# Row sums of the attention exponentials: from accumulators on ACT to one DVE reduction per four heads

## The chip, the cores and the metric

The kernel runs on one core of a Trainium2 chip. The metric is the time of one execution on the device in microseconds; for the kernel before it is the median of three runs. An engine is named as in the profile: PE (TensorE, matmuls; PEld its weight loads), DVE (VectorE), ACT (ScalarE), POOL (GpSimd) and SP (SyncE, which issues most of the transfers).

## What is computed

The kernel is one layer of a decoder on a prompt of 2048 rows by 1024 and a sample batch of 32 rows. A mixer has two groups of heads: a gated delta rule (4 heads of 128) and sliding-window attention with a learned sink per head (8 query heads of 64, 2 key heads, window 128). Then come an output projection and a squared-ReLU MLP. The change touches the attention of the prompt:

```python
s = einsum('...qhgd,...khd->...hgqk', q, k) * (HEAD_DIM_B ** -0.5)
s = where(mask, s, -inf)
m = maximum(max(s, axis=-1, keepdims=True), sk)            # sk: the sink logit of the head
p = exp(s - m)
p = p / (sum(p, axis=-1, keepdims=True) + exp(sk - m))
o = einsum('...hgqk,...khd->...qhgd', p, v)
```

Queries are taken in 16 tiles of 128 rows, and each tile sees 256 keys (its own block and the one before it).

## The kernel before

The program is a sequence of stages, each a block in which all engines have their own instruction list, with a barrier of all engines behind it (`m.clear_sems()`): prologue, projection, mixer (line 1102), sample_mixer, out_projection and mlp. What makes the mixer longer is therefore added to the whole.

The mixer goes through a plan written by hand (`slots()`, line 1090) of 22 slots. Every engine walks the same plan, and its order within a slot is fixed in its loop at the end of its block (lines 1461, 1600, 1848 and 1915; SP's at 1274). A slot holds up to five kinds of work: the main step of delta tile t, the preparation of the main step of tile t+1 ("mp"), up to two "preps" of decayed Gram matrices, attention tile n, and on DVE a part of the inversion of triangular blocks (`invert`). Attention tiles 0 to 3 lie in slots 0, 2, 4 and 5, ahead of the first main step; tiles 4 to 15 lie beside main steps 0 to 11. Main steps 0 to 3 also carry two preps each, main steps 4 to 6 each a part of an inversion, and main steps 12 to 15 have no attention. In slots 0 and 2 there are two preps, in slot 4 a whole inversion, in slot 5 the first mp.

An attention tile is done in two halves of four heads. For each half:

- PE computes the scores into PSUM (`scores`, lines 1427 to 1439); it waits for `s_ex`, the exponentials of the half before, since both halves use the same banks.
- DVE takes the maxima (`maxes`, lines 1819 to 1833: a reduction of 128x1024 at line 1825, two small operations, and the sink less the maximum).
- ACT takes the exponentials (`exps`, lines 1573 to 1586): four ACTIVATE of 128x256 at line 1581, with the sums of the rows from the engine's accumulator into `dn`, then one small exponential of the sink term at line 1586 (`s_es_`).
- DVE normalizes (`probs`, lines 1835 to 1846): sum plus sink term (1842), reciprocal (1844), and the product over 128x1024 (1846, `s_pr`).
- PE transposes the probabilities (`turn_probs`, line 1450), two quarters per half, ACT reads each (`read_probs`, 1592), and after the fourth PE multiplies by v (`attn_out`, 1457).

The order of DVE in a slot with main step and attention is: `less_v` (1786), `maxes(n, 0)` (1825), a prep, `state` (1795), a prep, `probs(n, 0)`, `scale_k` (1758), `scale_qk` (1766), `out_norm` (1801), `maxes(n, 1)`, `out_scale` (1809), `place_z32` (1773 to 1775), `probs(n, 1)`, `out_gate` (1816, `s_oa`), `place_z64` (1779), a part of `invert` (1714 to 1740). The order of ACT is: `read_v` (1571), a prep's `decay` (1524), `read_u` (1559), `exps(n, 0)`, a `decay`, `square_o` (1565), `scale_v` (1538), `exp_g` (1531), `exps(n, 1)`, `read_y32` (1546), `read_probs` twice, `read_y64` (1553), `read_probs` twice, `read_attn` (1598). PE's order is: `against_state` (1385), `attn_v` (1424), `scores(n, 0)` (1437), `new_v` (1393), a prep (1319), `out_state` (1403, 1404, 1408), a prep, `turn` (1330), `scores(n, 1)`, `level_y32` (1350), the first quarter of `turn_probs`, `level_z32` (1359), the second, `level_y64` (1368), `turn_out` (1415), the third, `level_z64` (1375), the fourth, `attn_out`.

SP waits for `s_oa` of main step t-1 (line 1252) before it issues the loads of the slot of main step t: z, the preps', those of attention (1222, 1225), and those of the next main step (1243 to 1272), in that order.

Of the kernel before, what the change touches and what calls it, by code (L numbers as in the profile page):

```python
# [22 lines left out]
ALU = mybir.AluOpType  # L23
ACT = mybir.ActivationFunctionType
AX = mybir.AxisListType
# [1076 lines left out]
def mixer(nc, io, k):  # L1102
# [5 lines left out]
    with ExitStack() as ctx:  # L1108
        m = Mem(nc, ctx)
# [49 lines left out]
        sm = m.sb("scores", [P, HB, 2 * W])  # L1159
        mx, nm, mm_, esk, dn, rc = (m.sb(x, [P, HB]) for x in ("score_max", "minus_max", "max_with_sink", "sink_exp", "prob_sum", "prob_recip"))  # L1160
# [25 lines left out]
        s_vT, s_vE, s_sc, s_mx, s_m, s_nm, s_esd, s_ex, s_es_, s_dn, s_rc, s_pr, s_pt, s_pe, s_ov, s_ob, s_obst = (m.sem(x) for x in (  # L1186
            "attn_v_turned", "attn_v_read", "scores_done", "max_done", "max_with_sink_done", "max_negated", "sink_less_max", "exp_done",
            "sink_exp_done", "prob_sum_done", "recip_done", "probs_done", "probs_turned", "probsT_read", "attn_out_done", "obT_done",
            "obT_stored"))
        s_fin0, s_fin = m.sem("last_rows_read"), k["states_stored"]  # L1190
        flat3 = lambda x: x[:].rearrange("p t h -> p (t h)")
        wide = lambda x, d: x.unsqueeze(len(x.shape)).broadcast_to(list(x.shape) + [d])
# [7 lines left out]
        with nc.Block() as block:  # L1200
# [304 lines left out]
            def _(act):  # L1505
# [67 lines left out]
                def exps(t, half):  # L1573
                    act.wait_ge(s_nm, 2 * t + half + 1)
                    if t > 0:
                        act.wait_ge(s_pt, 4 * (t - 1) + 2 * half + 2)
                        act.wait_ge(s_dn, 2 * (t - 1) + half + 1)
                    for g in range(2):
                        for e in range(2):
                            i = 4 * half + 2 * g + e  # L1580
                            last = a.activation(sm[:, i, :], ap[:, g, e * 256:e * 256 + 256], ACT.Exp, scale=float(DB) ** -0.5,
                                                bias=nm[:, i:i + 1], accum_out=dn[:, i:i + 1])
                    last.then_inc(s_ex, 1)
                    at = slice(4 * half, 4 * half + 4)
                    act.wait_ge(s_esd, 2 * t + half + 1)
                    a.activation(esk[:, at], esk[:, at], ACT.Exp).then_inc(s_es_, 1)
# [13 lines left out]
                for t, mp, preps, n, fwd in plan:  # L1600
                    if n is not None:
                        read_v(n)
                    for j in preps[0:1]:
                        decay(j)
                    if t is not None:
                        read_u(t)
                    if n is not None:
                        exps(n, 0)
                    for j in preps[1:2]:
                        decay(j)  # L1610
                    if t is not None:
                        square_o(t)
                    if mp is not None:
                        scale_v(mp)
                        exp_g(mp)
                    if n is not None:
                        exps(n, 1)
                    if mp is not None:
                        read_y32(mp)
                    if n is not None:  # L1620
                        read_probs(n, 0)
                        read_probs(n, 1)
                    if mp is not None:
                        read_y64(mp)
                    if n is not None:
                        read_probs(n, 2)
                        read_probs(n, 3)
                        read_attn(n)

            @block.vector  # L1630
            def _(dve):
                v = nc.vector
# [202 lines left out]
                def probs(t, half):  # L1835
                    n = 2 * t + half
                    at = slice(4 * half, 4 * half + 4)
                    dve.wait_ge(s_ex, n + 1)
                    dve.wait_ge(s_es_, n + 1)
                    if t > 0:  # L1840
                        dve.wait_ge(s_pr, n - 1)
                    v.tensor_tensor(rc[:, at], dn[:, at], esk[:, at], ALU.add).then_inc(s_dn, 1)
                    dve.wait_ge(s_dn, n + 1)
                    v.reciprocal(rc[:, at], rc[:, at]).then_inc(s_rc, 1)
                    dve.wait_ge(s_rc, n + 1)
                    v.tensor_tensor(sm[:, at], sm[:, at], wide(rc[:, at], 2 * W), ALU.mult).then_inc(s_pr, 1)

                for t, mp, preps, n, fwd in plan:
# [10 lines left out]
                    if n is not None:  # L1859
                        probs(n, 0)  # L1860
# [11 lines left out]
                    if n is not None:  # L1872
                        probs(n, 1)
# [1022 lines left out]
def decoder_layer(nc, io):  # L2896
# [5 lines left out]
    with ExitStack() as whole, ExitStack() as ctx:  # L2902
# [17 lines left out]
        with ExitStack() as front:  # L2920
# [3 lines left out]
            projection(nc, io, k)  # L2924
        k["w_o_raw"] = m.sb("w_o_raw", [P, KD, D])
        mixer(nc, io, k)
        sample_mixer(nc, io, k)
        out_projection(nc, io, k)
# [38 lines left out]
```

## Time and profile before

| | |
|---|---|
| median of 3 runs | 3235.54 us (3234.45 to 3238.74) |
| the profiled execution | 3246.96 us, its span 3245.2 us |
| PE busy | 2835.3 us (87% of the span) |
| DVE busy | 1498.3 us (46%) |
| ACT busy | 877.2 us (27%) |
| POOL busy | 296.5 us (9%) |

The page gives the busy time of each engine and, in 40 slices of the span, its busy share in tenths:

```profile
PE   4999999955576677589969999999998999999996
DVE  3646555525545643434544444444445444444444
ACT  2434333322233232113332111111122221112211
PEclk9999999976688788559989999999999999999998
```

One slice is 81 us. The last line is the clock that TensorE was granted, in tenths of full speed. The mixer lies in slices 9 to 17 (from 0: 8 to 16), where PE is at 5 to 7 tenths and not at 9.

### The profile page before, as it was taken

How to read it: one execution, taken by the hardware profiler on the slowest of the kernel's cores; microseconds unless marked ns; L12 is line 12 of the kernel's file. 1: busy time of each engine (PE TensorE's matmuls, PEld its weight loads, DVE VectorE, ACT ScalarE, POOL GpSimd, SP SyncE). 2: the span in 40 equal slices, each digit the busy share in tenths (PEclk: the TensorE clock that was granted, in tenths of full speed). 3: DMA queues.
4: the chain of work that ended last, by engine and by line, in shares of the span. 5: the costliest groups of instructions: out<-in, count | busy, mean ns of one | idle time of the engine just before them, and what ended most of it. 6: DMA issues, size and time to landing. Idle time of an engine off the chain costs nothing. (4 is left out here: it accounts for less than half of the span.)

```text
span 3245.2 us, 46180 instructions
## 1 busy us (share of the span) xinstructions
PE 2835.3 (87%) x18637; PEld 2478.1 (76%) x18637; DVE 1498.3 (46%) x2005; ACT 877.2 (27%) x1641; POOL 296.5 (9%) x437
## 2 busy tenths in 40 slices
PE   4999999955576677589969999999998999999996
PEld 3898989943355455478859899899886999899995
DVE  3646555525545643434544444444445444444444
ACT  2434333322233232113332111111122221112211
POOL 2111111120010000101110000000005000000003
PEclk9999999976688788559989999999999999999998
DMA  6555454424443233424542011011124111111112
GB/s 219 160 155 174 131 162 125 150 73 117 117 123 88 82 103 111 122 65 146 177 136 66 26 52 52 29 49 52 33 68 162 53 52 52 38 39 52 52 52 104
DMA packets 354392, 309.41 MB, mean 95 GB/s; under 512 B 41963, under 2 KB 308528, under 8 KB 354249
## 3 DMA queue, kind: packets, MB, share of 16 engines
q1 hardware_dynamic: 341256, 263.87, 27.7%
q0 software_dynamic: 13008, 43.79, 3.8%
q8 instruction: 87, 1.43, 0.2%
q14 instruction: 41, 0.33, 0.0%
HBM read 235.86 MB, written 72.70 MB: 95 GB/s over the span
## 5 line engine op out<-in xcount | busy, mean ns | idle before, releaser
L81 PE MATMUL up_ps<-h_hi,w_up_hi 128*128 128x264 f32 (+1 forms) x2048 | 580.8, 284 | 19.8 <-DVE h_lo L2837 12.0
L82 PE MATMUL up_ps<-h_lo,w_up_hi 128*128 128x264 f32 (+1 forms) x2048 | 583.7, 285 | 0.0
L83 PE MATMUL up_ps<-h_hi,w_up_lo 128*128 128x264 f32 (+1 forms) x2048 | 581.0, 284 | 0.0
L2859 DVE TENSOR_TENSOR y<-y,down_ps 128x1024 f32<-128x1024 f32 (+1 forms) x272 | 332.0, 1221 | 316.9 <-PE down_ps L83 316.4
L81 PE MATMUL down_ps<-w_down_hi,u_hi 128*128 128x512 f32 x1088 | 433.9, 399 | 17.9 <-issue 9.7
L83 PE MATMUL down_ps<-w_down_hi,u_lo 128*128 128x512 f32 x1088 | 430.0, 395 | 0.0
L82 PE MATMUL down_ps<-w_down_lo,u_hi 128*128 128x512 f32 x1088 | 428.2, 394 | 0.0
L81 PE MATMUL proj_ps<-h_hi,w_in_hi 128*128 128x262 f32 x1408 | 406.9, 289 | 14.2 <-DVE h_lo L688 12.1
L81 PEld LDWEIGHTS up_ps<-h_hi,w_up_hi 128*128 128x128 f32 x2048 | 389.7, 190 | 22.7 <-issue 13.5
L82 PE MATMUL proj_ps<-h_lo,w_in_hi 128*128 128x262 f32 x1408 | 401.9, 285 | 0.0
L83 PE MATMUL proj_ps<-h_hi,w_in_lo 128*128 128x262 f32 x1408 | 401.3, 285 | 0.0
L82 PEld LDWEIGHTS up_ps<-h_lo,w_up_hi 128*128 128x128 f32 x2048 | 388.9, 190 | 1.3
L83 PEld LDWEIGHTS up_ps<-h_hi,w_up_lo 128*128 128x128 f32 x2048 | 387.6, 189 | 0.0
L2849 DVE TENSOR_TENSOR relu<-relu 128x1056 f32<-128x1056 f32 (+1 forms) x64 | 81.6, 1275 | 490.8 <-ACT relu L2777 490.8
L81 PEld LDWEIGHTS proj_ps<-h_hi,w_in_hi 128*128 128x128 f32 x1408 | 267.6, 190 | 25.3 <-issue 24.8
L82 PEld LDWEIGHTS proj_ps<-h_lo,w_in_hi 128*128 128x128 f32 x1408 | 269.0, 191 | 0.0
L83 PEld LDWEIGHTS proj_ps<-h_hi,w_in_lo 128*128 128x128 f32 x1408 | 267.9, 190 | 0.0
L81 PEld LDWEIGHTS down_ps<-w_down_hi,u_hi 128*128 128x128 f32 x1088 | 205.8, 189 | 70.4 <-DVE y L2859 15.7
L83 PEld LDWEIGHTS down_ps<-w_down_hi,u_lo 128*128 128x128 f32 x1088 | 205.8, 189 | 48.3
L82 PEld LDWEIGHTS down_ps<-w_down_lo,u_hi 128*128 128x128 f32 x1088 | 206.8, 190 | 44.2
L2777 ACT ACTIVATE relu<-up_ps 128x264 f32<-128x264 f32 (+1 forms) x256 | 98.6, 388 | 484.9 <-PE up_ps L83 483.4
L2787 ACT CAST w_down_hi<-w_down_raw 128x1024 fp32r<-128x1024 f32 x64 | 64.0, 1048 | 603.5 <-PE down_ps L83 603.5
(495 smaller groups left out, 3898.6 us busy)
## 6 DMA issues: line engine op xcount, KB each, us to landing
w_in_raw<-in_w_in SPq DMA_DIRECT2D x88, 512.0 KB
w_up_raw<-in_w_up SPq DMA_DIRECT2D x66, 512.0 KB
w_down_raw<-in_w_down SPq DMA_DIRECT2D x64, 512.0 KB, 4.3
proj_scratch<-chunk_out POOLq DMA_DIRECT2D x88, 256.0 KB, 3.6
w_ada_cols<-in_w_ada SPq DMA_DIRECT2D x8, 2048.0 KB, 8.8
qkv<-proj_scratch SPq DMA_DIRECT2D x16, 768.0 KB, 7.0
p_w_ada_cols<-in_w_ada SPq DMA_DIRECT2D x4, 2048.0 KB, 15.5
prep_qk<-proj_scratch SPq DMA_DIRECT2D x16, 512.0 KB, 5.7
```

The source lines that it names most:

```text
L81: nc.tensor.matmul(out, whi, mhi, start=first, stop=False)
L82: nc.tensor.matmul(out, whi, mlo, start=False, stop=False)
L83: return nc.tensor.matmul(out, wlo, mhi, start=False, stop=last)
L2777: a.activation(ru[:, c, at], pu[:, j, 0:qn], ACT.Relu).then_inc(H.s_re, 1)
L2787: a.copy(dwh[:, c], dr[:, c]).then_inc(H.s_dwh, 1)
L2849: v.tensor_tensor(ru[:, c, 0:H.n], ru[:, c, 0:H.n], ru[:, c, 0:H.n], ALU.mult).then_inc(H.s_u, 1)
L2859: v.tensor_tensor(acc, acc, pd[r, (par * H.tiles + t) % 2], ALU.add).then_inc(H.s_y, 1)
```

## The change

The accumulator output of the exponentials goes, and DVE sums each half's four heads in one reduction of 128x1024 elements ahead of the addition of the sink term. A new semaphore orders the sum before the operation that reads it, and DVE's wait for ACT's small exponential (`s_es_`) moves behind the sum.

```diff
+        s_sum = m.sem("prob_row_sums_done")
...
                             last = a.activation(sm[:, i, :], ap[:, g, e * 256:e * 256 + 256], ACT.Exp, scale=float(DB) ** -0.5,
-                                                bias=nm[:, i:i + 1], accum_out=dn[:, i:i + 1])
+                                                bias=nm[:, i:i + 1])
...
                     dve.wait_ge(s_ex, n + 1)
-                    dve.wait_ge(s_es_, n + 1)
                     if t > 0:
                         dve.wait_ge(s_pr, n - 1)
+                    v.tensor_reduce(dn[:, at], sm[:, at], AX.X, ALU.add).then_inc(s_sum, 1)
+                    dve.wait_ge(s_sum, n + 1)
+                    dve.wait_ge(s_es_, n + 1)
                     v.tensor_tensor(rc[:, at], dn[:, at], esk[:, at], ALU.add).then_inc(s_dn, 1)
```

## Rows read from the trace of the kernel before

**Rows 1.** Busy us of PE, PEld, DVE, ACT, POOL in the mixer; PE's clock, DMA share, GB/s.
```profile
690.00:1320.00 630.00, 409.70 (x2647) 287.01 (x2647) 309.01 (x655) 195.12 (x613) 66.94 (x74) 0.75 0.38 106
```

**Rows 2.** Who waited for whom, 700 to 1320 us: us in total, times, longest.
```profile
DVE state L1795 <- PE delta_ps L1408: 61.7, 16, 6.7
...
PE attn_ps L1424 <- DMA attn_kT_vT<-proj_scratch: 43.1, 13, 12.1
```

**Rows 3.** Timeline of DVE, main step 8, attention tile 12: start, us, operation, [idle before it].
```profile
1147.94 1.12 DVE L1795 SCALAR_TENSOR_TENSOR state<-state,g_last_exp,delta_ps 128x128 f32<-128x128 f32 x4 [3.01 <-PE delta_ps L1408]
1148.98 0.15 DVE L1842 TENSOR_TENSOR prob_recip<-prob_sum,sink_exp 128x4 f32<-128x4 f32 x1
...
1150.52 0.68 DVE L1758 TENSOR_TENSOR k_factored<-delta_ps,minus_state_factor 128x512 f32<-128x512 f32 x1
...
1153.05 1.22 DVE L1825 TENSOR_REDUCE score_max<-attn_ps 128x4 f32<-128x1024 f32 x1
...
1159.41 0.28 DVE L1773 COPY XT<-delta_ps 32x128 f32<-32x128 f32 x1 [4.08 <-PE delta_ps L1361]
...
1160.32 0.17 DVE L1842 TENSOR_TENSOR prob_recip<-prob_sum,sink_exp 128x4 f32<-128x4 f32 x1
...
1160.73 1.23 DVE L1846 TENSOR_TENSOR scores<-scores,prob_recip 128x1024 f32<-128x1024 f32 x1
1162.56 0.75 DVE L1816 SCALAR_TENSOR_TENSOR oaT<-delta_ps,vcol,zT 128x512 f32<-128x512 f32 x1 [0.59 <-PE delta_ps L1415]
```

**Rows 4.** Timeline of ACT in the same slot.
```profile
1154.70 0.47 ACT L1581 ACTIVATE scores<-attn_ps,minus_max 128x256 f32<-128x256 f32 x1 [4.70 <-DVE minus_max L1832]
1155.08 0.19 ACT L1581 ACTIVATION_READ_ACCUMULATOR scores<-attn_ps,minus_max 128x1 f32 x1
...
1156.51 0.21 ACT L1586 ACTIVATE sink_exp<-sink_exp 128x4 f32<-128x4 f32 x1
```

**Rows 5.** Line 1581: instructions, min/median/max ns.
```profile
L1581 ACT ACTIVATE scores<-attn_ps,minus_max x128: 464/474/524, 711.3 to 1244.3; 128x256 f32<-128x256 f32 x128
```

**Rows 6.** Line 1524, four ACTIVATE of 128x128 without accumulator: ns of one; one group of four.
```profile
L1524 ACT ACTIVATE decay<-delta_ps,minus_g_cumsum x64: 358/367/378, 710.3 to 977.0; 128x128 f32<-128x128 f32 x64
...
714.24 1.14 ACT L1524 ACTIVATE decay<-delta_ps,minus_g_cumsum 128x128 f32<-128x128 f32 x4 [0.93 <-PE delta_ps L1309]
```

**Rows 7.** Timeline of DVE in an inversion: a reduction of 1024 elements out of SBUF.
```profile
1104.66 1.22 DVE L1723 TENSOR_REDUCE blocks_X<-block_products 128x64 f32<-128x1024 f32 x1
1105.91 1.88 DVE L1721 TENSOR_TENSOR block_products<-blocks_X,blocks_Y 128x1024 f32<-128x1024 f32 x1
```

**Rows 8.** Timeline of PE at the end of that slot and the start of the next.
```profile
1162.31 1.06 PE L1450 MATMUL attn_ps<-ident,scores 128*128 128x128 f32 x4
...
1169.30 0.44 PE L1424 MATMUL attn_ps<-ident,attn_kT_vT 128*128 128x128 f32 x2 [0.76 <-DMA attn_kT_vT<-proj_scratch]
```

**Rows 9.** Timeline of SP's DMA issues: the first load of the next slot.
```profile
1163.34 0.38 SPq L1253 DMA_DIRECT2D zT<-proj_scratch  x1
```

**Rows 10.** Timeline of DVE: less_v of main step 5, directly behind a part of an inversion.
```profile
1032.73 0.69 DVE L1786 TENSOR_TENSOR kS_less_v_then_o_squares<-delta_ps,v_over_r 128x512 f32<-128x512 f32 x1
```

**Rows 11.** Timeline of attention tile 0: ACT's second exponentials, DVE's normalization, PE's third quarter.
```profile
720.18 0.47 ACT L1581 ACTIVATE scores<-attn_ps,minus_max 128x256 f32<-128x256 f32 x1 [4.80 <-DVE minus_max L1832]
...
722.31 0.16 DVE L1842 TENSOR_TENSOR prob_recip<-prob_sum,sink_exp 128x4 f32<-128x4 f32 x1 [2.10 <-ACT sink_exp L1586]
...
722.72 1.22 DVE L1846 TENSOR_TENSOR scores<-scores,prob_recip 128x1024 f32<-128x1024 f32 x1
...
724.68 1.09 PE L1450 MATMUL attn_ps<-ident,scores 128*128 128x128 f32 x4 [0.77 <-ACT probsT L1592]
```

**Rows 12.** Busy time in two slots of the same work (columns as in rows 1).
```profile
1159.41:1187.45 28.04, 20.26 (x156) 14.62 (x157) 13.12 (x29) 11.03 (x34) 2.57 (x3) 0.87 0.35 99
...
1215.53:1247.69 32.16, 21.23 (x156) 15.28 (x157) 13.11 (x29) 10.94 (x34) 2.56 (x3) 0.82 0.30 87
```

**Rows 13.** Timeline of PE in the second of these.
```profile
1227.92 0.44 PE L1424 MATMUL attn_ps<-ident,attn_kT_vT 128*128 128x128 f32 x2 [3.75 <-DMA attn_kT_vT<-proj_scratch]
```

## The prediction

> **What bounds the kernel now.** I began with the busy shares in 40 slices and the busy time by stage, to see where the change lies. PE is nearly always busy elsewhere, but in the mixer it is busy for 410 us of 630, DVE for 309 and ACT for 195 [rows 1]. No engine bounds this stage by its own work. I went on to the list of waits of the stage: DVE waits for PE 16 times ahead of the state update, and PE 13 times for the load of k and v [rows 2]. The engines hand one chain to and fro. So what counts is not how busy DVE is but which of its operations stand in the chain. The timeline of one slot shows that. DVE wakes at 1147.94, when PE's state product is there, and from then to the second maxima at 1153.05 no operation of it waits: state, `probs(n, 0)`, `scale_k`, `scale_qk`, `out_norm`, `maxes(n, 1)` follow one another [rows 3]. ACT meanwhile sits idle for 4.70 us until the second negated maxima are there, and then does its exponentials [rows 4]; behind them stand `read_y32`, PE's `level_z32`, and DVE's `place_z32`, for which DVE has waited 4.08 us. `probs(n, 1)` follows at once, `out_gate` 0.59 us after its product, and 0.03 us after `out_gate` has ended (1163.31) SP issues the loads of the next slot [rows 3, 9], whose k and v PE then waits for [rows 8]. Both halves' `probs` are in the chain. The gaps of DVE lie elsewhere: ahead of `state` and of `place_z32`.
>
> **The added reduction.** It is a sum over 128x1024 elements with a wait of DVE on itself behind it. A reduction of the same size out of SBUF starts at 1104.66 and the operation that waits for it at 1105.91: c = 1.25 us [rows 7]. It is added 32 times, 40 us of DVE in all. Its end bounds are narrow (1.22 us is the bare duration), so I take 1.25.
>
> **The removed accumulators.** There are 128 [rows 5]. The read shows as 0.19 us, but it overlaps the ACTIVATE before it: four heads with it take 1156.51 - 1154.70 = 1.81 us, so 0.453 each [rows 4]. Without it the nearest are four ACTIVATE of 128x128 with the same kind of bias: 1.14 us for the four, 0.367 for one, so a start every (1.14 - 0.367)/3 = 0.258 us [rows 6]. Durations grow by 0.474 - 0.367 = 0.107 us from 128 to 256 columns [rows 5, 6], which gives 0.365 for the form wanted. The saving is 0.088 per head, s = 0.35 us per half. From below it is 0 (the reads overlap wholly), from above 4 x (0.453 - 0.258) = 0.78 us. I take 0.35, since both its rows are the same function unit and bias, one step of size away.
>
> The Trainium skill (ScalarE: Activation LUTs, What ACT_TABLE_LOAD costs) has such an ACTIVATE take about 280 ns and 0.833 ns per column, with an overlap of 93 ns between two. By that one would start every 0.400 us, the half would save 0.21 us and the sum below would be about 2 us longer; for 128 columns it gives 387 ns where the trace has 367, so I go by the trace.
>
> **A slot with main step and attention.** The sum in `probs(n, 0)` has no gap in front of it, and the chain behind it has none either, so `maxes(n, 1)` is 1.25 late. The exponentials give back 0.35, and `place_z32` is 0.90 late. The saving in `exps(n, 0)` buys nothing: what ACT does next waits for PE. The second sum makes the product of `probs(n, 1)` end 0.90 + 1.25 = 2.15 late, at 1161.96 + 2.15 = 1164.11. Two things hang on it:
> - `out_gate` could have started at 1161.88 (two such operations overlap by 0.08) and waited for PE till 1162.56 [rows 3]. It is now late by 2.15 - 0.68 = 1.47, SP's loads with it, and so k and v for the next slot.
> - PE's third transpose started at 1162.31 [rows 8], 0.35 behind the product. With 0.05 for the signal it is late by 1.85, and with it `level_z64`, `attn_out` and `against_state`.
>
> In the next slot PE had waited 0.76 us for k and v [rows 8]. PE comes 1.85 late, the load 1.47 late, so the load still ends last and the slot costs 1.47. The sum's wait queues nothing more than these on DVE; POOL and SP only follow. The moved wait for the small exponential costs nothing: in the second half it has ended at 1156.72, 3.6 us before the sum would start [rows 3, 4], and in tile 0 at about 722.2, before the sum ends.
>
> Where DVE is full with an inversion behind `place_z64` (main steps 4 to 6), `less_v` starts with no idle time [rows 10] and the loads have long landed; such a slot costs 1.85. So does the last one with attention (step 11), behind which no k and v are waited for.
>
> **The slots before the first main step.** In tile 0 DVE waits for ACT ahead of its second `probs`: exponentials at 720.18, line 1842 at 722.31 [rows 11]. The sum can start once the fourth exponential has ended, 3 x 0.365 + 0.474 + 0.04 = 1.61 us after the first began, and line 1842 follows at 2.86 in place of 2.13: only 0.73 instead of 1.25. The first sum is paid in full. The product ended at 723.94 and ends 1.98 late, at 725.92; PE's third quarter stood at 724.68 [rows 11], so tile 0 costs 725.97 - 724.68 = 1.29. Tile 1 is the same. Tile 2 has this wait in both halves and one of PE ahead of its second maxima: by the same steps 1.0. Tile 3 has it in the first half alone: 0.73 - 0.35 + 1.25 = 1.63.
>
> **The sum.** Tiles 0 to 3: 1.29 + 1.29 + 1.0 + 1.63 = 5.2. Main steps 0 to 3 and 7 to 10: 8 x 1.47 = 11.8. Steps 4 to 6 and 11: 4 x 1.85 = 7.4. Together 24.4 us. A barrier ends the stage, so all of it stays. The profiled execution (3246.96 us, 11.4 above the median of the runs) would become 3271.4, and the median 3235.54 + 24.4 = 3259.9, 0.75% more. With s = 0 the 14 or so halves in which the saving is in the chain give 5 more, with s = 0.78 they give 6 less: 18 to 29 us, 3254 to 3265.
>
> **The rivals.**
> - **Loads land later.** One slot of the same work took 32.16 us where another took 28.04, and in it PE waited 3.75 us for k and v and not 0.76 [rows 12, 8, 13]. Shifted issues can meet other transfers. Three more such slots: 3 x 4.1 = 12, 3272.
> - **The clock of PE.** The mixer's mean grant is 0.75, and PE fell to the lower level (1.2 of 2.4 GHz) after gaps in its work again and again; the same work kept it busy for 20.26 us at a mean grant of 0.87 and for 21.23 at 0.82 [rows 1, 12]. Longer gaps may cost every one of 11 slots up to 1 us: 11 us, 3271. The Trainium skill (TensorE: Matmul & The Clock Gate, HAM oscillation) says that waits between bursts of matmuls bring the low clock and that every burst then starts slow. By that rule the time would come out above the sum.
> - **The sums fall into gaps.** DVE idles 3.01 us before `state` and 4.08 before `place_z32` [rows 3]. If the order on DVE let the sums slip there, only the first tiles would pay: 3241, within noise. The fixed order speaks against it.
> - **Faster.** PE's waits for k and v come to 43.1 us, 12.1 of them once [rows 2]. If loads issued later landed among fewer others and these 12 waits went, 31 us would come back, and 24.4 - 31 = -7: 3229. It decides from 2 us given back per slot. Against it: the loads are issued by the chain itself, so they shift with it.
> - **The reads stay in.** If the accumulator reads were still issued, s = 0: 3265.
>
> **How the numbers follow.** A measurement of this kernel can tell about 0.2%, 6.5 us, from no change. The sum as worked out gets 0.70, later loads or clock 0.15, a larger saving (s toward 0.78, 3254) 0.04, reads that stay 0.03, sums in gaps 0.05, faster 0.03. Slower: 0.92, same 0.05, faster 0.03. The likeliest is the sum, 3260. The range takes its bounds, widened below for a step that is covered where I saw no cover, and above to the later loads: 3249 to 3273.
>
> **What would show it.** 32 reductions at 1.22 us and no accumulator reads; ACT's four heads in about 1.45 us; line 1842 1.25 us after the sum's start; DVE still without idle time from `state` to the second maxima; `place_z32` to `place_z32` 29.5 us in the steady slots; the mixer some 24 us longer, the other stages unchanged. Wrong it would be if the waits ahead of `state` or for k and v shrink by as much as DVE gains, or if ACT's four heads take under 1.1 us.

## The result, and the profile after

The changed kernel takes 3266.93 us (median of 5 runs, 3259.27 to 3270.0) where the kernel before, run beside it, takes 3238.35 (5 runs, 3234.45 to 3246.27). The ratio is 1.0082 (95% interval 1.0061 to 1.0102), which is 26.5 us more (20 to 33); the two medians lie 28.6 us apart. The forecast was 24.4 us more, and 3260 us with a range from 3249 to 3273.

The two profiled executions lie closer together than the medians: 3259.27 us is the fastest of the changed kernel's five, 7.7 under its median, and 3246.96 is 8.6 above the median of before. So this pair of traces holds only 12.3 us of the difference. A slot can be read from it; the sum has to come from the medians.

The page of the changed kernel, busy time of each engine:

```profile
PE 2844.3 (87%) x18637; PEld 2474.6 (76%) x18637; DVE 1537.5 (47%) x2037; ACT 866.6 (27%) x1513; POOL 298.0 (9%) x437
```

DVE is 39.2 us busier than before (forecast: 40), ACT 10.6 less. Busy time by stretch, same columns as [rows 1]: the mixer, one slot with preps (main step 2) and two steady ones:

```profile
690.00:1320.00 630.00, 413.50 (x2610) 278.29 (x2610) 343.95 (x676) 181.55 (x481) 64.47 (x72) 0.72 0.37 102
...
910.74:947.98 37.24, 28.14 (x176) 18.57 (x177) 18.87 (x40) 12.34 (x34) 4.07 (x5) 0.77 0.47 131
1164.33:1194.07 29.74, 21.14 (x156) 14.88 (x157) 15.55 (x31) 10.32 (x26) 2.57 (x3) 0.79 0.33 93
1194.07:1225.51 31.44, 22.84 (x156) 15.24 (x157) 15.56 (x31) 10.32 (x26) 2.56 (x3) 0.72 0.32 89
```

The slot of main step 2 in the kernel before:

```profile
913.48:951.38 37.90, 27.78 (x176) 19.38 (x177) 16.44 (x37) 13.05 (x42) 4.07 (x5) 0.82 0.46 129
```

Two readings. The steady slots have grown from 28.04 [rows 12] to 29.74 and 31.44, with the same count of matmuls; the second has the lower mean clock, 0.72 against 0.79. The slot with preps has become shorter, 37.24 against 37.90, also at a lower mean clock.

The chain itself is in the timeline of DVE, main step 8, the slot of [rows 3]:

```profile
1151.96 1.12 DVE L1796 SCALAR_TENSOR_TENSOR state<-state,g_last_exp,delta_ps 128x128 f32<-128x128 f32 x4 [3.01 <-PE delta_ps L1409]
1153.00 1.21 DVE L1842 TENSOR_REDUCE prob_sum<-scores 128x4 f32<-128x1024 f32 x1
1154.25 0.16 DVE L1845 TENSOR_TENSOR prob_recip<-prob_sum,sink_exp 128x4 f32<-128x4 f32 x1
...
1158.32 1.22 DVE L1826 TENSOR_REDUCE score_max<-attn_ps 128x4 f32<-128x1024 f32 x1
...
1164.33 0.28 DVE L1774 COPY XT<-delta_ps 32x128 f32<-32x128 f32 x1 [3.72 <-PE delta_ps L1362]
...
1166.90 1.22 DVE L1849 TENSOR_TENSOR scores<-scores,prob_recip 128x1024 f32<-128x1024 f32 x1
1168.16 0.75 DVE L1817 SCALAR_TENSOR_TENSOR oaT<-delta_ps,vcol,zT 128x512 f32<-128x512 f32 x1
```

and in that of ACT, the second exponentials of the same tile (columns as in [rows 4]):

```profile
1159.98 1.57 ACT L1582 ACTIVATE scores<-attn_ps,minus_max 128x256 f32<-128x256 f32 x4 [5.95 <-DVE minus_max L1833]
1161.42 0.22 ACT L1587 ACTIVATE sink_exp<-sink_exp 128x4 f32<-128x4 f32 x1
```

The sum pushes what follows by 1154.25 - 1153.00 = 1.25 us. ACT's four heads take 1161.42 - 1159.98 = 1.44 where they took 1.81, so 0.37 comes back. From the state update to `place_z32` it was 1159.41 - 1147.94 = 11.47 us [rows 3] and is 1164.33 - 1151.96 = 12.37: 0.90 more. Still nothing waits between state and the second maxima, and the 3.01 us ahead of state are as they were.

What the forecast did not have shows on PE. Its timeline from the third quarter of `turn_probs` to the next slot's k and v, first for a slot of 29.74 us, then for one of 31.44:

```profile
1168.18 1.12 PE L1451 MATMUL attn_ps<-ident,scores 128*128 128x128 f32 x4 [0.75 <-DVE scores L1849]
...
1172.07 1.94 PE L1458 MATMUL attn_ps<-probsT,attn_v 128*64 128x512 f32 x8 [0.68 <-ACT probsT L1593]
...
1175.03 0.44 PE L1425 MATMUL attn_ps<-ident,attn_kT_vT 128*128 128x128 f32 x2
...
1197.93 1.11 PE L1451 MATMUL attn_ps<-ident,scores 128*128 128x128 f32 x4 [0.75 <-DVE scores L1849]
1200.02 1.12 PE L1451 MATMUL attn_ps<-ident,scores 128*128 128x128 f32 x4
1201.81 3.68 PE L1458 MATMUL attn_ps<-probsT,attn_v 128*64 128x512 f32 x8 [0.68 <-ACT probsT L1593]
...
1206.53 0.38 PE L1425 MATMUL attn_ps<-ident,attn_kT_vT 128*128 128x128 f32 x2
```

The same engine in the kernel before, in a steady slot and in main step 2:

```profile
926.83 0.69 PE L1424 MATMUL attn_ps<-ident,attn_kT_vT 128*128 128x128 f32 x2 [4.14 <-DMA attn_kT_vT<-proj_scratch]
...
928.30 2.08 PE L1437 MATMUL attn_ps<-attn_kT_vT,attn_qT 64*128 64x256 f32 x8
930.31 1.86 PE L1393 MATMUL delta_ps<-kS_less_v_then_o_squares,XT 128*128 128x128 f32 x8
...
1164.18 0.66 PE L1450 MATMUL attn_ps<-ident,scores 128*128 128x128 f32 x4
1165.51 1.94 PE L1457 MATMUL attn_ps<-probsT,attn_v 128*64 128x512 f32 x8 [0.68 <-ACT probsT L1592]
```

Before, PE went from `turn_out` into the third quarter without a wait, the fourth quarter took 0.66 us and `attn_out` 1.94. Now PE waits 0.75 us for the product ahead of the third quarter, the fourth takes 1.12, and `attn_out` 3.68, which is the same eight matmuls at about half the speed: PE's clock stays at its lower level (1.2 of 2.4 GHz). `attn_out` is that slow in 9 of the 13 slots with attention behind a `place_z32`, where before it was in one. The wait ahead of the third quarter stands in all 13 (0.75 us in twelve, 1.80 in the first), so it does not bring the slow `attn_out` every time: in the slot of 29.74 us it is there and `attn_out` takes 1.94. From the third quarter to `attn_v` the steady slot took 1169.30 - 1162.31 = 6.99 us before [rows 8]; now it takes 6.85 in the first slot and 8.60 in the second. With the third quarter 1.85 late, these make +1.7 and +3.5, which is what the two slots have grown by (29.74 and 31.44 from 28.04).

Where preps are in the slot, PE waited 4.14 us for k and v and had time to lose. The same stretch of the changed kernel, main step 2:

```profile
918.48 3.68 PE L1458 MATMUL attn_ps<-probsT,attn_v 128*64 128x512 f32 x8 [0.67 <-ACT probsT L1593]
...
924.85 0.44 PE L1425 MATMUL attn_ps<-ident,attn_kT_vT 128*128 128x128 f32 x2 [1.48 <-DMA attn_kT_vT<-proj_scratch]
...
925.65 1.13 PE L1438 MATMUL attn_ps<-attn_kT_vT,attn_qT 64*128 64x256 f32 x8
926.71 1.16 PE L1394 MATMUL delta_ps<-kS_less_v_then_o_squares,XT 128*128 128x128 f32 x8
```

The slow `attn_out` is covered, and `scores` and `new_v` run in 1.13 and 1.16 us and not 2.08 and 1.86. The low clock has moved to where it costs nothing. So these slots became 0.8 us shorter where the forecast had +1.47. (One execution of each kernel: with the accumulators kept, experiment 1, two of these slots took 40.8 and 41.8 us in the profiled execution.)

The list of waits, 700 to 1320 us (columns as in [rows 2]), has for k and v:

```profile
PE attn_ps L1425 <- DMA attn_kT_vT<-proj_scratch: 26.7, 6, 11.9
```

PE waits for k and v 6 times and not 13 [rows 2]. PE comes last, not the load.

The distances from one `place_z32` to the next, added up over the mixer, in the two profiled executions (us; the forecast split in the same way, a slot's cost is put whole into the row of its main step, though about 1 us of step 11's falls into the last row):

| stretch | before | after | difference | forecast |
|---|---|---|---|---|
| mixer's start to the first `place_z32` (tiles 0 to 3) | 152.7 | 152.8 | +0.1 | about +5 |
| main steps 0 to 3 | 148.6 | 145.3 | -3.2 | +5.9 |
| main steps 4 to 6 | 104.4 | 109.3 | +4.9 | +5.6 |
| main steps 7 to 11 | 153.9 | 162.2 | +8.3 | +7.7 |
| last `place_z32` with attention to the end | 80.9 | 83.1 | +2.2 | 0 |
| mixer | 640.4 | 652.6 | +12.2 | +24.4 |

The fourth row of before holds the slot of 32.16 us [rows 12]; without its late load the difference would be 12. The stages ahead of the mixer are 1.1 us shorter, those behind it 1.1 us longer.

### The profile page after: what moved, and what is told of

It is laid out like the page before. It is cut to its first block and busy times, and to the rows that moved or that the text cites. A ratio compares the mean times of both kernels' runs of the same rounds, so it can differ in the third digit from the quotient of the medians.

```text
span 3257.5 us, 46114 instructions
## 1 busy us (share of the span) xinstructions
PE 2844.3 (87%) x18637; PEld 2474.6 (76%) x18637; DVE 1537.5 (47%) x2037; ACT 866.6 (27%) x1513; POOL 298.0 (9%) x437
## 5 line engine op out<-in xcount | busy, mean ns | idle before, releaser
L81 PEld LDWEIGHTS proj_ps<-h_hi,w_in_hi 128*128 128x128 f32 x1408 | 267.0, 190 | 26.8 <-issue 26.1
```

Source lines behind the costliest of these rows:

```text
L81: nc.tensor.matmul(out, whi, mhi, start=first, stop=False)
```

## The experiments

Each ratio is against the kernel before, run on the same chip beside it (median 3238 to 3240 us). The differences in us are worked out from the ratios, which are not those of the medians: for most kernels the two agree within 3 us, but the median of experiment 1 lies 33.7 us above the kernel before where its ratio gives 28, and that of experiment 2 lies 0.3 above where its ratio gives 4.2 below.

**1. What are the accumulator reads worth?** The changed kernel with the accumulators kept beside the sums (they are overwritten):

```diff
-                                                bias=nm[:, i:i + 1])
+                                                bias=nm[:, i:i + 1], accum_out=dn[:, i:i + 1])
```

> The change as made, but the exponentials still give their accumulator output (the sum of DVE overwrites it). Theory (both sums stand in the chain, the accumulators cost 0.35 us per half of four heads, of which about 14 halves are in the chain): 5 us above the changed kernel, some 30 us above the kernel before. Rival (the accumulator read costs its full 0.78 us per half): 11 us above the changed kernel, 37 above the kernel before. In the trace four heads take 1.81 us here as before; the theory has 1.45 in the changed kernel.

Measured: 3273.54 us, 1.0086 (1.0065 to 1.0108), +28 us. The four heads take 1.81 us again. The time lies 1.3 us above the change by the ratios and 5.1 by the medians; the intervals are several us wide, so the forecast's 5 us can be neither confirmed nor excluded. That 0.37 us come back per half stands on the traces alone.

**2. Is it the sums?** The row sums are left out altogether: no accumulators, no reduction, the sums set to 1 once, so its probabilities are not normalized.

```diff
-                                                bias=nm[:, i:i + 1], accum_out=dn[:, i:i + 1])
+                                                bias=nm[:, i:i + 1])
...
+                v.memset(dn[:], 1.0)
```

> Leaves the row sums out altogether: no accumulator output and no reduction; the sums are a constant 1. That is the saving on ACT alone. Theory: 0.35 us in each of about 14 halves that are in the chain, 5 us faster than the kernel before. Rival (read costs 0.78): 11 us faster. Rival (the change's time came from ACT's timing or from the clock, not from the sum): this one is slower than the kernel before, too.

Measured: 3240.17 us, 0.9987 (0.9974 to 1.0), -4.2 us. ACT's four heads take 1146.17 - 1144.73 = 1.44 us, as in the changed kernel.

So in this order of DVE, sums that cost nothing at all would bring about 4 us by the ratio (0 to 8 by its interval), and the 32 reductions cost about 26.5 + 4.2 = 31 us, of the 40 us that DVE works at them. Part of what this kernel gains it loses at the end of the mixer (below, behind 12).

**3 and 4. Which half pays?** One half's sum on DVE, the other half's from the accumulators (`half == 1` in the second kernel):

```diff
+                                                **({} if half == 0 else {'accum_out': dn[:, i:i + 1]}))
...
+                    if half == 0:
+                        v.tensor_reduce(dn[:, at], sm[:, at], AX.X, ALU.add).then_inc(s_sum, 1)
+                        dve.wait_ge(s_sum, t + 1)
```

> DVE sums the first half of each tile, the second half keeps its accumulators. Theory: nothing gives the 1.25 us back in the slots with a main step, 12 x 1.25 = 15, and 2 x 1.25 + 0.3 + 0.7 in tiles 0 to 3: 18.5 us slower than the kernel before. Rival (the sums fall into gaps): within 5 us of it.

> DVE sums the second half of each tile, the first half keeps its accumulators. Theory: the exponentials give 0.35 back, and of the sum's 1.25 us PE's chain covers 0.35 and out_gate's wait 0.68: 0.22 per slot in which k and v are waited for (8), 0.60 in the other 4, and about 1.7 in tiles 0 to 3: 6 us slower than the kernel before. With the first half's 18.5 this makes the whole. Rival (both sums cost alike): 12 us.

Measured: the first half 3256.68 us, 1.0043 (1.0027 to 1.006), +14 us; the second 3252.25, 1.0035 (1.0022 to 1.0047), +11.3. Together 25, the change within its interval. But the split is not the expected one: the first half was to cost 18.5 and the second 6. In the first, the steady slots take 29.2 to 30.0 us and `attn_out` 1.94 in 12 of 13. In the second they take 30.1 to 30.6 and `attn_out` 3.6 to 3.7 in 9 of 13. PE's timeline of the second:

```profile
1158.52 1.11 PE L1451 MATMUL attn_ps<-ident,scores 128*128 128x128 f32 x4 [0.75 <-DVE scores L1851]
...
1162.40 3.68 PE L1458 MATMUL attn_ps<-probsT,attn_v 128*64 128x512 f32 x8 [0.68 <-ACT probsT L1594]
```

The gap ahead of the third quarter and the slow `attn_out` come with the second sum.

**5. Is it the gap?** The kernel with the second half's sum again, and between `turn_out` and the third quarter PE does three transposes of the identity, whose results nobody reads:

```diff
+                        if a is not None:
+                            for _ in range(3):
+                                tr(dp[:, 1, 0:P], ident[:], ident[:])
```

> The kernel in which DVE sums the second half, with three transposes of the identity on PE between turn_out and the third quarter of turn_probs, in slots with both (into a part of PSUM that nobody reads then; they leave the result alone). In that kernel PE is idle for 0.75 us there and multiplies by v (attn_out) at the lower clock, 3.68 us, in nine of 13 slots; before the change it took 1.94 in all but one. Theory (the late sum opens a gap on PE, and the gap brings the lower clock): with the gap filled attn_out takes 1.94 again in all but two or three, the steady slots fall from 30.4 to about 28.6 us, and the kernel is within 5 us of the kernel before, 7 to 10 us faster than without the filling. Rival (the clock at attn_out has nothing to do with the gap): still 3.68 in most slots, and 11 us slower than the kernel before.

Measured: 3245.69 us, 1.0020 (1.0008 to 1.0031), +6.5 us: 4.9 us less than with the gap, by more work. PE's timeline:

```profile
1156.80 0.85 PE L1495 MATMUL delta_ps<-ident 128*128 128x128 f32 x3
...
1157.77 0.77 PE L1451 MATMUL attn_ps<-ident,scores 128*128 128x128 f32 x4
...
1160.60 1.94 PE L1458 MATMUL attn_ps<-probsT,attn_v 128*64 128x512 f32 x8 [0.68 <-ACT probsT L1597]
```

Nothing is in the gap but dummy work, and `attn_out` is back at 1.94 us in 12 of 13 slots, and the steady slots take 28.3 to 29.1 us. That filling the gap takes the low clock away there, and that this is worth about 2 us per steady slot, is shown. The whole kernel gains less than that, and the 6.5 us that are left cannot be read as the delay of the second sum: the end of the mixer is 7.6 us longer than in the kernel before (below, behind 12).

**6 and 7. The place on DVE.** `probs(n, 1)` ahead of `place_z32`, in the gap of 3.7 to 4 us in which DVE waits for PE; once on the kernel with the second sum alone, once on the changed kernel:

```diff
-                    if mp is not None:
-                        place_z32(mp)
                     if n is not None:
                         probs(n, 1)
+                    if mp is not None:
+                        place_z32(mp)
```

> DVE sums the second half of each tile, but probs(n, 1) stands ahead of place_z32, where DVE had 4 us of idle time; its work is the same. Theory: the sum is covered and 0.35 us of the exponentials is kept, no gap opens on PE, attn_out at 1.94; within 5 us of the kernel before, rather faster than slower. Rival (a sum of 1.25 us costs what it lasts, wherever it stands): 11 us slower, as with the sum behind place_z32.

> The changed kernel with probs(n, 1) ahead of place_z32. Theory: the second half's sum is covered, the first half's stays (0.90 us per slot with a main step, some 4 us in tiles 0 to 3): 15 us slower than the kernel before, 11 us faster than the change as made; attn_out at 1.94 us in all but one or two slots. Rival (both cost alike): as the change as made, 26 us slower.

Measured: 3235.77 us, 0.9993 (0.9982 to 1.0004), and 3257.24, 1.0061 (1.0048 to 1.0074), +19.8 us. DVE's timeline of the first:

```profile
1143.47 1.22 DVE L1844 TENSOR_REDUCE prob_sum<-scores 128x4 f32<-128x1024 f32 x1 [0.97 <-ACT scores L1582]
...
1149.39 0.75 DVE L1818 SCALAR_TENSOR_TENSOR oaT<-delta_ps,vcol,zT 128x512 f32<-128x512 f32 x1 [2.25 <-PE delta_ps L1416]
```

The kernel with the reduction that cost 11 us is now as fast as the kernel before: the sum stands in a gap, and `out_gate` waits 2.25 us for PE behind it. The kernel before with this move and no sum was not run; in the order of 8 to 11 the move alone gave 1.9 us. In the changed kernel the move gives back 6.7 us, though 11 were expected; `attn_out` is at 1.94 in all its slots and the steady ones take 29.0 to 29.7. The rest is lost at the end of the mixer (below, behind 12).

**8 to 11. Another order for the first half.** In the kernel before, accumulators kept, DVE does `probs(n, 0)` ahead of `state`, and behind it `maxes(n, 1)` and `out_norm` ahead of `scale_k` and `scale_qk` (slots with a main step alone):

```diff
+                    if n is not None and t is not None:
+                        probs(n, 0)
                     if t is not None:
                         state(t)
                     for j in preps[1:2]:
                         decayed(j)
-                    if n is not None:
+                    if n is not None and t is None:
                         probs(n, 0)
+                    if n is not None:
+                        maxes(n, 1)
+                    if t is not None:
+                        out_norm(t)
                     if mp is not None:
                         scale_k(mp)
                         scale_qk(mp)
-                    if t is not None:
-                        out_norm(t)
-                    if n is not None:
-                        maxes(n, 1)
```

`best_first_sum` adds the edit of 3 to it, `best_gap` that of 6, and `after_best` has both and both halves' sums on DVE.

> The kernel before with its accumulators, with the order of DVE changed alone: in slots with a main step probs(n, 0) ahead of state, and maxes(n, 1) ahead of scale_k, scale_qk and out_norm. This uses the gap ahead of state and takes about 2.3 us of DVE's work out of the chain to the second exponentials in each of 12 slots, 1.8 in the slot before them: 28 us faster than the kernel before, if what bounds the stage is the chain through DVE. Rival (PE's scores or the loads of k and v are next in line): under 12 us faster.

> The reordered kernel (probs(n, 0) ahead of state, maxes(n, 1) ahead of scale_k, scale_qk and out_norm) with the first half of each tile summed by DVE. In the old order this sum cost 14 us. Theory: it now stands in a gap (line 1842 waits 2.08 us for ACT, of which the earlier end of the exponentials frees 0.5, and the second maxima wait 1.06 us for PE behind it), so nothing but tiles 0 to 2 pays: within 5 us of the reordered kernel, 24 to 27 us faster than the kernel before. Rival (the sum costs what it lasts): 12 to 15 us slower than the reordered kernel.

> The reordered kernel with its accumulators, and probs(n, 1) ahead of place_z32 too. DVE's work behind the second maxima then ends when level_z32 does, so place_z32 is not late, and the third quarter of the transposes no longer waits 0.35 us: 4 us faster than the reordered kernel, 30 us faster than the kernel before. Rival (PE's own chain bounds that part): equal to the reordered kernel.

> Both sums on DVE in the order of the last one. The first sum is covered. The second makes DVE's work between the second maxima and place_z32 longer than PE's and ACT's way there: place_z32 1.2 us late per slot, 12 us slower than the reordered kernel, 14 to 16 faster than the kernel before. Rival (the change costs its 26 us in any order): within 5 us of the kernel before.

| kernel | sums on DVE | us | ratio (95%) | against before |
|---|---|---|---|---|
| `best` | none | 3209.51 | 0.9918 (0.9904 to 0.9932) | -26.6 |
| `best_first_sum` | first half | 3214.37 | 0.9925 (0.9912 to 0.9938) | -24.3 |
| `best_gap` | none | 3208.22 | 0.9912 (0.9899 to 0.9924) | -28.5 |
| `after_best` | both | 3233.19 | 0.9982 (0.9972 to 0.9992) | -5.8 |

DVE's timeline and one steady slot of `best`:

```profile
1152.07 1.11 DVE L1795 SCALAR_TENSOR_TENSOR state<-state,g_last_exp,delta_ps 128x128 f32<-128x128 f32 x4
...
1154.25 1.23 DVE L1825 TENSOR_REDUCE score_max<-attn_ps 128x4 f32<-128x1024 f32 x1 [1.06 <-PE attn_ps L1437]
...
1160.62 0.28 DVE L1773 COPY XT<-delta_ps 32x128 f32<-32x128 f32 x1 [1.55 <-PE delta_ps L1361]
```

```profile
1134.64:1160.62 25.98, 20.64 (x156) 14.95 (x157) 13.22 (x30) 11.04 (x34) 2.57 (x3) 0.83 0.38 107
```

The normalization fills what was a wait of 3 us ahead of state, and the second maxima start 2.2 us behind state and not 5.1 [rows 3]: 8.55 us from state to `place_z32` and not 11.47, and slots of 25.98 and not 28.04. In this order the first half's sum fits too. DVE's timeline of `best_first_sum`:

```profile
1128.40 1.22 DVE L1844 TENSOR_REDUCE prob_sum<-scores 128x4 f32<-128x1024 f32 x1 [1.57 <-ACT scores L1582]
...
1132.64 1.23 DVE L1827 TENSOR_REDUCE score_max<-attn_ps 128x4 f32<-128x1024 f32 x1 [0.32 <-PE attn_ps L1438]
```

It is 2.3 us slower than `best` by the ratios (4.9 by the medians), where the same sum cost 14 in the old order; the wait of 1.06 us ahead of the second maxima has shrunk to 0.32. With both sums the order is worth less than was expected, -5.8 and not about -15, and 23 us behind `best_gap`. DVE's timeline of a steady slot shows the second sum, which starts as `out_scale` ends:

```profile
1171.49 1.21 DVE L1842 TENSOR_REDUCE prob_sum<-scores 128x4 f32<-128x1024 f32 x1
...
1174.29 0.27 DVE L1774 COPY XT<-delta_ps 32x128 f32<-32x128 f32 x1
```

`place_z32`, which waited 1.55 us for PE in `best`, follows the product at once. That costs about 1.3 us per steady slot (26.8 to 27.5 us, against 25.5 to 26.1 in `best_gap`) where 1.2 was expected. In all 12 slots this would be 16 of the 23 us. The rest lies in the slots with preps and inversions and was not settled.

**12. Is the low clock a cost of the whole change?** The changed kernel with the transposes of 5:

> The change as made, with the three filling transposes on PE between turn_out and the third quarter. Theory: attn_out takes 1.94 us in nearly all slots (3.5 to 3.7 in nine of 13 in the changed kernel). That gives back 1.74 us in each slot in which nothing covers it (main steps 4 to 11, of which five or six are at the lower clock: about 9 us); in main steps 0 to 3 the wait for k and v covered it, and there the lower clock returns to the scores and new_v, as in the kernel before, up to 2 us per slot the other way. So 2 to 9 us faster than the changed kernel, 17 to 24 slower than the kernel before; steady slots at 29.5 us in place of 31. Rival (no effect of the gap in this kernel): as the changed kernel, 26 us slower.

Measured: 3265.66 us, 1.0079 (1.0062 to 1.0096), +25.6 us. `attn_out` is at 1.94 in 12 of 13 slots, but the total is what it was. Two slots, a steady one and the one of main step 2:

```profile
1175.08:1205.10 30.02, 20.67 (x159) 14.68 (x160) 15.55 (x32) 10.32 (x26) 2.57 (x3) 0.84 0.33 92
...
919.95:961.53 41.58, 29.62 (x179) 20.56 (x180) 18.95 (x39) 12.34 (x34) 4.07 (x5) 0.79 0.41 117
```

The steady slots gain about 0.9 us each (31 to 30), and the slots with preps go from 37.2 to between 39.8 and 41.6. Their mean clock does not show why (0.79 here, 0.77 in the changed kernel's slot of 37.24), but the rows of PE do. In the slot of 41.58 us `scores` and `new_v` take 2.08 us each and the product of the first prep 3.41:

```profile
940.65 3.41 PE L1320 MATMUL delta_ps<-prep_qk 128*128 128x256 f32 x8
```

In the changed kernel the three take 1.13, 1.16 and 1.89 in that slot: 3.4 of the 4.3 us that it has grown by. So the low clock left one place and came back in another, and over the stage the two cancel. The five runs of the changed kernel have a mean granted clock of 0.909, the six of this one 0.916, the kernel before 0.917: this kernel has the clock of the kernel before and is still 25.6 us slower. That speaks for the delay in DVE's chain as the cause of most of the 26 us. No kernel here keeps the low clock out of the stage, so how much of them is delay alone is not shown.

**The end of the mixer.** In `no_sum`, `second_filled`, `second_gap` and `after_gap` the last part of the mixer, which the edits do not touch, runs at a lower clock. The slot of main step 14, which has no attention, in the kernel before and then in `second_gap` (columns as in [rows 1]):

```profile
1285.52:1302.50 16.98, 12.34 (x109) 10.27 (x109) 7.02 (x15) 3.69 (x10) 1.81 (x2) 0.80 0.40 116
...
1270.77:1291.21 20.44, 15.30 (x109) 13.17 (x109) 7.02 (x16) 3.70 (x10) 1.81 (x2) 0.67 0.33 96
```

From the last `place_z32` with attention to the end of the mixer these four take 87.5 to 88.8 us; the kernel before takes 80.9, the changed kernel 83.1, the others 78.0 to 84.8. Why was not tested. It hides a part of what the four gain ahead of it: from the first `place_z32` to the last with attention `after_gap` is 9.9 us shorter than the changed kernel, close to the 11 expected, and then loses 4.5.

## Why the prediction was right

**The sum.** 24.4 us were forecast, 26.5 (20 to 33) measured, and the mechanism is the one named: an operation of 1.25 us in a chain of DVE that has no gap. Kernels 6 and 9 are the best evidence, since they have the same reductions in gaps and are no slower than the kernel before, and 2.3 us slower than `best`. The size is right in part by luck: by halves 18.5 and 6 us were expected and 14 and 11.3 measured, and the misses offset each other.

**The terms of a slot** hold to a few hundredths: 1.25 for the sum, 0.37 for 0.35 on ACT, `place_z32` 0.90 late as forecast. The third quarter starts 3.85 us behind `place_z32` and not 2.90 [rows 3, 8], so 0.90 + 0.95 = 1.85 late, as forecast. `out_gate` starts 3.83 behind it and not 3.15: 1.58 late for 1.47. By the Trainium skill (ScalarE: Activation LUTs, What ACT_TABLE_LOAD costs) four exponentials without accumulator would start 0.400 us apart, an estimate from its figures; the trace has 1.44 / 4 = 0.36, and the measurement decides.

**The step that failed** is "PE comes 1.85 late, the load 1.47 late, so the load still ends last and the slot costs 1.47". It priced a late third quarter as a delay alone. The quarter also opened a gap of 0.75 us on PE, and in 9 of 13 slots `attn_out` behind it ran at the lower clock, 3.68 us in place of 1.94. So the steady slots take 29.7 to 31.4 us and not 29.5, and PE and not the load ends last there. In slots with preps the load does end last, and k and v come (924.85 - 910.74) - (926.83 - 913.48) + 0.90 = 1.66 us late, near the 1.47. But there the wait of 4.14 us covered the slow `attn_out`, and the mask, `scores` and `new_v` behind the load ran at the higher clock and gave back 0.47 + 0.95 + 0.70 = 2.1 us, for which the forecast had no term. One term was too small by 0.2 to 1.9 us in each steady slot, the other too large by 2.3 in each slot with preps. These misses pull against each other, which the forecast did not know; in the profiled pair they do not cancel (12.2 us against 24.4), and why the medians come out at the sum is not shown.

**Tiles 0 to 3** were put at 5.2 us. The profiled pair shows 0.1, other kernels up to 5 (152.7 before, 157.4 with the reads kept). The traces show why it is so little: in tiles 0 and 1 the kernel before ran PE's first prep product at the lower clock (3.55 and 3.62 us), the changed kernel did not (1.89 in both). Tile 0, before and after:

```profile
710.01 3.55 PE L1319 MATMUL delta_ps<-prep_qk 128*128 128x256 f32 x8
...
708.12 1.89 PE L1320 MATMUL delta_ps<-prep_qk 128*128 128x256 f32 x8
```

Behind it, from the second prep product to the third quarter, tile 0 takes 724.68 - 714.04 = 10.64 us before and 722.72 - 710.52 = 12.20 after: 1.56 more where 1.29 was forecast. So in tile 0 the delay is there, and the clock of this one execution covers it. The half of the difference that the profiled pair does not hold stays open: the late load (4.1 us) and these two slow products (3.4) are in the trace of before and would make 7.5 of the 8.6 us that it lies above its median, but no trace of a median execution of either kernel exists.

**The signs.** The prediction would have been wrong if DVE's waits ahead of `state` or PE's for k and v shrank by as much as DVE gains. They shrank, from 61.7 to 54.4 us and from 43.1 to 26.7, but DVE works 39.2 us more.

**The rivals.** The clock was given a place within 0.15, with a cost up to 11 us. As a mechanism it came true: kernel 5 shows it. As a sum it did not: kernel 12 takes the low clock away from `attn_out`, gets it back in the slots with preps, and saves nothing that can be told from zero. The Trainium skill (TensorE: Matmul & The Clock Gate, HAM oscillation) blames waits between bursts of matmuls; the traces agree in so far as filling one wait of 0.75 us, in a stage with many, brought `attn_out` from 3.68 to 1.94 us in most slots, while four slots had a wait there and ran at 1.94 all the same. Its rule would have had the total come out above the sum, and it did by 2 us, which is inside the interval. The profiled execution shows no load that came later than before. The sums fell into no gap in the changed order, and did when put there. The reads went.

## What to carry to other kernels

Before an operation is moved to the engine that seems less busy, look where in that engine's own order it will stand. The same reduction of 1.25 us cost 11 to 14 us in 16 places of the chain and about 0 to 2 in the gaps, and moving DVE's order alone, with no work removed, gave 27 us. When an edit makes PE wait in a new place, price the matmuls behind the wait at both clock levels, and look whether a wait for a load covers the difference. Then read the stretches that the edit does not touch as well: the low clock may have moved there.

## What the runs showed of the hardware

- With a gap of 0.75 us in PE's work ahead of eight small transposes, the eight matmuls behind them took 3.5 to 3.7 us in 9 of 13 slots and 1.94 in the others. With three dummy transposes in the gap they took 1.94 in 12 of 13.
- Taking the low clock away from one place of a stage brought it back in another (37.2 us slots to 39.8 to 41.6), with no net gain. That those slots lengthened for this reason is read from PE's rows in one of them (2.08, 2.08 and 3.41 us for 1.13, 1.16 and 1.89); no kernel tests it alone.
- In four kernels a slot that no edit touches took 20.4 us at a mean granted clock of 0.67, and in the kernel before 17.0 at 0.80.
- The accumulator read shows as 0.19 us in a row of its own, but four of them cost 0.37 us in all: 0.09 each.
